# One woven stage for the recurrent branch, the projections and block-sparse attention, with tokens dealt to the cores in alternate pieces

## What was changed

- Tokens are dealt to the two cores of a pair in alternate pieces of 512. Each core lays out its sequence so that its own pieces are the odd ones of eight; the first core has a masked piece in front. Query group g then attends to 8g+8 chunks of 128 keys, 80 a head in place of 104.
- The recurrent stage, the two merges, the tables and attention (`phase_rnn`, `phase_merge(g)`, `phase_tables`, `phase_att`) go. In their place stand `phase_mix` and one `phase_merge` for both branches; small rotary tables are made in the modulation stage.
- `phase_mix` has 724 steps. Step t does one score step of head t // 80 - 1 and, by t % 10, a part of piece t // 10: the recurrent branch of channel block c, and keys, values and (in odd pieces) queries of head c. Keys, values, queries and masks are double-buffered by head. The first 80 steps have no attention, the last 84 no projections.
- Keys, queries and values are projected with the tokens' activations stationary and 128 weight columns moving. Norm and rotation run with tokens on the partitions; keys and queries are then transposed.
- The exponentials are the stationary operand of the weighted sum, and the values with a column of ones the moving one (129 columns); the result is divided, transposed and written to DRAM.
- The recurrent outputs also go to DRAM, and the merge reads both from there.
- Of the 96 casts 4 are issued in the norm stage, 68 in `phase_mix` (one each ten steps), 10 in the merge and 14 in routing.

```diff
...
+                    if g % 4 == 3:
+                        cast_weights(e, g // 4)
...
+        def phase_mix():
...
+            kT = [AR.get(BF16, [LT]) for _ in range(2)]; vb = [AR.get(BF16, [32, 130]) for _ in range(2)]
+            qT = [AR.get(BF16, [T]) for _ in range(2)]; mbT = [AR.get(BF16, [T], parts=16) for _ in range(2)]
...
+            pT = [AR.get(BF16, [512]) for _ in range(4)]
...
+            bS = [pb[0], pb[1]]; bO = [pb[2], pb[3]]; bK, bT, bX, bG = pb[4], pb[5], pbtF[0], pbtF[1]
...
+            SPAN = 80
+            END = 9 * SPAN + 4
+
+            def chunks(g):
+                c0 = 8 * g + 4
+                return [("A0", c0, 0, 512), ("A1", c0 + 1, 128, 384), ("B0", c0 + 2, 256, 256),
+                        ("B1", c0 + 3, 384, 128)] + [("P", c, 0, 512) for c in range(c0)]
+
+            steps = [(g, ci) for g in range(4) for ci in range(8 * g + 8)]
+            group_end = {7: 0, 23: 1, 47: 2, 79: 3}
...
             def own(n):
+                return 0 <= n < N and n % 2 == 1
...
             def pe(e):
+                def scores(t):
...
+                    s = bS[t % 2]
+                    q0 = g * 512
+                    qs = q0 + co
+                    e.matmul(s[:, 0:nq], lhsT=kT[w][:, kc * 128:(kc + 1) * 128], rhs=qT[w][:, qs:qs + nq], start=True, stop=False)
+                    if kind == "P":
+                        b = kc // 2
+                        m = e.matmul(s[:, 0:nq], lhsT=ident_bf[0:16, b:b + 1].to_broadcast([16, 128]), rhs=mbT[w][:, qs:qs + nq],
+                                     start=False, stop=True)
...
+                def weighted(t):
...
+                    e.wait_ge(*A.at("exp", t))
+                    end = 8 * g + 7
+                    for qt in range(co // 128, 4):
+                        m = e.matmul(bO[qt // 2][:, (qt % 2) * 129:(qt % 2) * 129 + 129],
+                                     lhsT=pT[t % 4][:, qt * 128 - co:qt * 128 - co + 128], rhs=vb[w][:, kc, 0:129],
+                                     start=(ci == 0 and qt % 2 == 0), stop=(ci == end and qt % 2 == 1))
+                    m.then_inc(*P.tick("o", t))
...
+                def project(name, n, bank, w):
+                    for j in range(4):
                         for k in range(8):
+                            m = e.matmul(bank[:, j * 128:(j + 1) * 128], lhsT=hT[:, k, tok(n, j)], rhs=w[:, k, :],
                                          start=(k == 0), stop=(k == 7))
+                    m.then_inc(*P.tick(name, n))
...
+                def channels(name, n, bank, w):
+                    for k in range(8):
+                        m = e.matmul(bank[:, :], lhsT=w[:, k, :], rhs=hT[:, k, cols(n)], start=(k == 0), stop=(k == 7))
+                    m.then_inc(*P.tick(name, n))
...
+                for t in range(-1, END):
+                    if att(t + 1):
+                        scores(t + 1)
+                    n, d = t // 10, t % 10
+                    c, j = piece(n)
...
+                            channels("x", n, bX, wx[c % 2])
...
+                    if d == 1 and fill(n):
...
+                        project("k", n, bK, wk[c % 2])
...
+                            e.wait_ge(*V.at("xb", n))
+                            project("v", n, bX, wv[c % 2])
+                    if d == 4 and own(n):
+                        if n >= 3:
+                            e.wait_ge(*V.at("gzx", n - 2))
+                        channels("gr", n, bG, wgr[c % 2])
+                    if d == 5 and fill(n):
+                        e.wait_ge(*V.at("v", n))
                         e.wait_ge(*G.at("xcb", n))
+                        e.matmul(bX[:, :], lhsT=wga[c % 2], rhs=xcb[n % 2], start=True, stop=True).then_inc(*P.tick("r", n))
...
+                        if own(n):
+                            e.wait_ge(*V.at("k96", n))
+                            project("q", n, bK, wq[c % 2])
+                    if d == 7 and fill(n):
+                        e.wait_ge(*A.at("er", n))
+                        e.matmul(bX[:, :], lhsT=wgx[c % 2], rhs=xcb[n % 2], start=True, stop=True).then_inc(*P.tick("i", n))
...
+                        for qt in range(4):
+                            m = e.transpose(bTb[:, qt * 128:(qt + 1) * 128], kbf[:, qt, :], ident_bf)
+                        m.then_inc(*P.tick("kT", n))
+                    if att(t):
+                        weighted(t)
...
             def act(e):
...
+                for t in range(-1, END):
+                    if att(t + 1):
+                        hd, g, ci, kind, kc, co, nq = where(t + 1)
+                        e.wait_ge(*P.at("s", t + 1))
+                        if t + 1 >= SPAN + 4:
+                            e.wait_ge(*P.at("o", t - 3))
+                        e.activation(out=pT[(t + 1) % 4][:, 0:nq], in_=bS[(t + 1) % 2][:, 0:nq], func=AF.Exp,
+                                     scale=SCALE).then_inc(*A.tick("exp", t + 1))
...
+                    if d == 7:
+                        if fill(n):
+                            e.wait_ge(*A.at("er", n))
+                            e.activation(out=er, in_=er, func=AF.Ln, bias=1.0).then_inc(*A.tick("er2", n))
+                        if own(n):
+                            e.wait_ge(*P.at("q", n))
+                            e.wait_ge(*V.at("kss", n))
+                            e.activation(out=sq, in_=bK[:, :], func=AF.Square).then_inc(*A.tick("qsq", n))
+                        if fill(n):
+                            e.wait_ge(*A.at("er2", n))
+                            e.activation(out=er, in_=er, func=AF.Exp, scale=-1.0).then_inc(*A.tick("r", n))
+                            if n:
+                                e.wait_ge(*V.at("h", n - 1))
+                            e.wait_ge(*A.at("r", n))
+                            e.activation(out=aa, in_=er, func=AF.Exp, scale=s1[:, c:c + 1]).then_inc(*A.tick("aa", n))
...
             def dve(e):
...
+                            m = e.reciprocal(out=rl[:, 2 * i:2 * i + 2].unsqueeze(2),
+                                             in_=bO[i][:, 0:258].rearrange("p (a b) -> p a b", a=2)[:, :, 128:129])
+                        m.then_inc(*V.tick("rl", hd, g))
+                        e.wait_ge(*V.at("rl", hd, g))
+                        for i in range(2):
+                            m = e.tensor_tensor(out=yn[:, 2 * i:2 * i + 2, :], in0=bO[i][:, 0:258].rearrange("p (a b) -> p a b", a=2)[:, :, 0:128],
+                                                in1=rl[:, 2 * i:2 * i + 2].unsqueeze(2).to_broadcast([128, 2, 128]), op=ALU.mult)
...
+                    if d == 4 and fill(n):
+                        cast_weights(e, 4 + n)
+                    if d == 4 and N <= n < N + 4:
+                        cast_weights(e, 4 + n)
...
+        def phase_merge():
...
+                    cast_weights(e, 72 + i)
...
             def pe(e):
                 for i in range(32):
...
+                    for g in range(2):
+                        for k in range(8):
+                            ins = e.matmul(bL[i % 2][g][:, :], lhsT=wgl[g][:, k, m * 128:(m + 1) * 128],
+                                           rhs=hT[:, k, (2 * pc + 1) * 512:(2 * pc + 2) * 512], start=(k == 0), stop=(k == 7))
+                        ins.then_inc(*P.tick("l", i, g))
+                        for k in range(8):
+                            ins = e.matmul(bZ[i % 2][g][:, :], lhsT=wbr[g][:, k, m * 128:(m + 1) * 128],
+                                           rhs=yp[pc % 2][g][:, k, :], start=(k == 0), stop=(k == 7))
+                        ins.then_inc(*P.tick("g", i, g))
...
+                    if t < 14:
+                        cast_weights(e, 82 + t)
...
+def own_rows(core):
+    b, h = core // 2, core % 2
+    return b, np.concatenate([np.arange((2 * g + h) * 512, (2 * g + h + 1) * 512) for g in range(4)])
...
```

More of the change, by code:

```diff
@@ L203, in act @@
                 e.activation(out=sccol, in_=ccol, func=AF.Silu).then_inc(*A.tick("silu"))
+                for w in (0, 1):
+                    e.wait_ge(*V.at("rr5", w))
+                    e.activation(out=(sn, cs)[w], in_=rr[w], func=AF.Sin).then_inc(*A.tick("sincos", w))
                 e.wait_ge(*P.at("cols", 1))
@@ new lines, in dve @@
+                for cc, ss_, k_, g_ in ((CCk, SSk, 8, 0), (CCq, SSq, 4, 2)):
+                    for half in (0, 1):
+                        lo, hi = half * 16, half * 16 + 16
+                        for pc in range(4):
+                            if g_ == 0:
+                                csl, snl = cs[:, pc * 8:pc * 8 + 8, :], sn[:, pc * 8:pc * 8 + 8, :]
+                            else:
+                                csl, snl = cs[:, pc * 8 + 4:pc * 8 + 8, :], sn[:, pc * 8 + 4:pc * 8 + 8, :]
+                            if half == 0 and pc == 0:
+                                e.wait_ge(*A.at("sincos", 1))
+                            e.tensor_tensor(out=cc[:, pc * k_:(pc + 1) * k_, lo:hi], in0=csl,
```

(80 more changed lines are left out.)

1100 lines of the change are left out of this document (500 added, 600 removed).

## What the kernel has to compute

```python
h = rms_norm(x, norm1_g) * (1.0 + sc1) + sh1                # 1024 channels
xr, gr, q, k, v, gl = split(h @ w_in)                       # 7 x 1024 columns
# recurrent branch, 8 blocks of 128 channels
xc = conv_b + sum(conv_w[i] * shift(xr, i) for i in range(4))
r = sigmoid(block(xc, w_rg_a) + b_rg_a); ig = sigmoid(block(xc, w_rg_x) + b_rg_x)
log_a = -8.0 * r * softplus(-lru_lambda); a = exp(log_a)
u = sqrt(-expm1(2 * log_a)) * ig * xc                       # factor 1 for the first token
y_rnn = scan(h_t = a_t * h_(t-1) + u_t) * gelu(gr)
# attention, 8 heads of 128; blocks of 256 keys
q, k = partial_rope(rms_norm(q)), partial_rope(rms_norm(k)) # 32 of 128 dims rotated
gate = q . mean(k of a block); sel = top 3 past blocks
y_att = softmax(own block causal + selected blocks) @ v
mixed = sum_g(sigmoid(gl_g + b_gate_g) * (branch_g @ w_branch_g)) @ w_out
x = x + g1 * mixed
x = x + g2 * moe_ffn(...)                                   # top 4 of 32 experts
```

## The kernel as it stood

| | |
|---|---|
| measured time, median of 3 runs | 5379.63 us (5375.2 to 5399.81) |
| span of the profiled execution, slowest core | 5361.6 us |
| spans of the eight cores | 5254.3 to 5361.6 us |
| TensorE matmul busy | 3580.8 us (67%) |
| VectorE busy | 2061.8 us (38%) |
| ScalarE busy | 1725.6 us (32%) |
| GpSimd busy | 1078.8 us (20%) |
| DMA queue that carries the weights, share of 16 engines | 55.5% |
| mean granted TensorE clock, slowest core | 0.796 |

### One profiled run, no edit

How to read it: one execution, slowest core, us unless ns; L and a number is a source line. 1 busy time by engine, 2 the same in 40 slices (tenths; PEclk the granted TensorE clock), 3 DMA queues, 4 the chain that set the end, 5 groups by cost and what they waited for, 6 DMA issues and landing times.

```text
span 5361.6 us, 54611 instructions; the slowest of 8 cores (5254.3 to 5361.6 us)
## 1 busy us (share of the span) xinstructions
PE 3580.8 (67%) x16403; PEld 1568.3 (29%) x16403; DVE 2061.8 (38%) x3618; ACT 1725.6 (32%) x2896; POOL 1078.8 (20%) x1032
## 2 busy tenths in 40 slices
PE   5543334328477969687887869844438678798987
PEld 5411111103223233232323232322214334344443
DVE  1354345332523141323313140333335445566654
ACT  2554445431333434343434334111102112222221
POOL 0033223220000000000000000013334334344443
PEclk9866666669778879697968777966659889899998
DMA  5794253010799967647492900122258898767696
GB/s 168 201 113 79 51 90 64 0 24 12 84 111 108 112 98 79 96 52 100 50 132 41 121 1 1 32 86 84 81 217 240 246 267 232 209 173 224 168 276 171
DMA packets 139338, 629.00 MB, mean 117 GB/s; under 512 B 66896, under 2 KB 79568, under 8 KB 119856
## 3 DMA queue, kind: packets, MB, share of 16 engines
q0 software_dynamic: 122624, 585.76, 55.5%
q1 hardware_dynamic: 12048, 27.16, 1.5%
q10 hardware_dynamic: 4384, 12.58, 0.8%
HBM read 1224.88 MB, written 279.72 MB: 281 GB/s over the span
## 4 chain that ended last, share of the span: by engine, by line
PE 42%; DVE 16%; DMA 15%; issue 10%; ACT 9%; POOL 6%; DVEq 1%; ACTq 0%; another core or an unknown queue 0%; POOLq 0%; SPq 0%
DMA out<-arena 7%; PE pl L899 5%; PE pg L850 5%; DMA arena<-xg_scr,xidx_sb 4%; PE pg L847 4%; PE py L901 4%; PE pg L1482 3%; PE pl L1490 3%; PE py L1471 3%; PE py L821 2%; PE pg L629 2%; PE pl L633 2%; DVE arena L537 2%; POOL arena L586 2%; POOL arena L588 1%
## 5 line engine op out<-in xcount | busy, mean ns | idle before, releaser
L955 ACT ACTIVATE arena<-pg 128x512 bf16<-128x512 f32 (+1 forms) x832 | 473.0, 572 | 649.2 <-PE pg L850 463.5
L1016 DVE RECIPROCAL arena<-py 128x512 f32<-128x512 f32 x32 | 107.4, 3357 | 964.1 <-PE py L901 964.1
L1471 PE MATMUL py<-arena 128*128 128x512 bf16 x1520 | 375.6, 404 | 5.7 <-ACT arena L1510 5.2
L899 PE MATMUL pl<-arena 128*128 128x512 bf16 (+1 forms) x832 | 345.7, 416 | 43.6 <-ACT arena L955 39.9
L847 PE MATMUL pg<-arena 128*128 128x512 bf16 (+1 forms) x832 | 349.6, 420 | 30.5 <-ACT arena L955 21.7
L1482 PE MATMUL pg<-arena 128*128 128x512 bf16 x1520 | 346.8, 382 | 32.3 <-ACT arena L1504 16.0
L784 POOL DMA_DIRECT2D arena<-w_in x24 | 21.4, 906 | 1688.7 <-PE pg L798 1270.3
L901 PE MATMUL py<-arena 128*128 128x512 bf16 (+1 forms) x832 | 345.6, 415 | 0.0
L1490 PE MATMUL pl<-arena 128*128 128x512 bf16 x1520 | 343.6, 379 | 0.0
L850 PE MATMUL pg<-arena 16*128 16x512 bf16 x704 | 301.1, 428 | 0.0
L821 PE MATMUL py<-arena 128*32 128x512 f32 x192 | 127.8, 754 | 243.8 <-DVE arena L1002 243.8
(11 more groups left out here) (304 smaller groups left out, 6370.9 us busy)
## 6 DMA issues: line engine op xcount, KB each, us to landing
wupb_scr<-w_up POOLq DMA_DIRECT2D x64, 2048.0 KB, 58.7
wdnb_scr<-w_down POOLq DMA_DIRECT2D x32, 2048.0 KB, 91.1
arena<-ada_w POOLq DMA_DIRECT2D x16, 1024.0 KB, 6.7
arena<-x_own SPq DMA_DIRECT2D x24, 512.0 KB, 4.3
arena<-w_in POOLq DMA_DIRECT2D x8, 1024.0 KB, 13.0
out<-arena POOLq DMA_DIRECT2D x16, 512.0 KB, 3.0
arena<-w_in POOLq DMA_DIRECT2D x24, 256.0 KB, 6.3
arena<-ada_w ACTq DMA_DIRECT2D x2, 2048.0 KB, 12.7
```

The costliest lines, as they stand in the source:

```text
L899: e.matmul(pb[2 + g4 % 2][:, co:co + nq], lhsT=vb_[:, kc, :], rhs=pT[ci % 3][:, 0:nq], start=(ci == 0), stop=(ci == len(ch) - 1))
L955: e.activation(out=pT[ci % 3][:, 0:nq], in_=pb[ci % 2][:, 0:nq], func=AF.Exp, scale=SCALE).then_inc(*A.tick("exp", n))
L1471: m = e.matmul(py[:, nb * 512:(nb + 1) * 512], lhsT=aT[:, k, :], rhs=wd(t, k, nb * 512), start=(k == 0), stop=(k == 7))
```

## Forecast, written ahead of the run

Pieces were taken as bound by engines tied to each other, TensorE the busiest. Mix stage 1600 us, merge 260 and casts 40 turn 3225 into about 1900, so 5380 - 1325 = 4055; predicted 4050 us, 8 in 10 between 3840 and 4320.

## Measured

New time over old: 0.771, so faster.

The changed kernel takes 4155.9 us against 5399.8 us for the kernel before on the same chip; the ratio is 0.771, with a 95% interval of 0.767 to 0.775, so it is faster by 23%. The span of the profiled execution is 4154.3 us against 5361.6.

The account below looks back on a forecast made before the run.

Parts of the forecast that it names:

- The recurrent stage is bound by no engine: Recurrent stage before the change, 961 us: TensorE is busy 344 us of it, VectorE 402, ScalarE 445.
- 24 of 104 attention steps a head fewer: Attention: the change removes 24 of 104 score steps a head; no separate time was given.
- A woven piece of ten steps at 24.5 us: Mix stage: recurrent work and projections inside ten attention steps take 24.5 us; 56 such pieces make 1370 us.
- engines bound to each other within two steps and uneven steps: Mix stage: engines tied within two steps and differing heavy steps put a piece at 24.5 us, above TensorE's about 19.
- The eight pieces without attention at 135 us: Start of the mix stage: eight pieces without attention take about 135 us.
- The last 84 steps at 97 us: End of the mix stage: the last 84 steps, at some 1.15 us each, take 97 us.
- One cast a piece fits, barely: Mix stage: a cast's transfer takes 17 us, so one cast fits in each piece of 24.5 us, barely.
- Casts put into the norm, the merge and routing, 40 us: Outside the mix stage: casts put into the norm, the merge and the routing stage add 40 us.
- One merge of the same matmuls at 260 us: After the mix stage: one merge, with the same matmuls as the two before, takes 260 us.
- The cheaper weighted sum: Attention steps in the mix stage: scores and weighted values take about 0.65 us of TensorE a step, an estimate.
- The strongest way to the other side: Mix stage: waits among five engines make pieces serial at low clock, 46 us each, about 5400 us; chance of slower 0.01.

## Review

### Why the prediction was right, and the two terms that were not

The forecast was 4050 us, between 3840 and 4320; 4155.9 us were measured. The direction, the size and the stage that pays were right. Two terms of the sum were mis-sized, both where casts of the expert weights stand beside loads and stores: the stages outside the mix stage, and its attention-only tail.

The main cause of the gain is that streams of work that stood in stages of their own now share one order of small steps. With exactly the same work issued per head as a pass of pieces and then a pass of attention steps, the kernel took 4618 to 4674 us against 4144 to 4156 us woven, and the recurrent branch, a stage of 936 us before, costs 412 us among the projections (3969 against 3557 us with and without its arithmetic).

- **The recurrent stage is bound by no engine, attention's projections wait for short chains, and laid into the attention steps they cost far less than in stages of their own: right in the amount, and the reason is shown in part.** Laying attention into the pieces is worth the 495 us between those two kernels; the stage itself grew by 492. The prediction saw only waits that are filled. The traces show a second way: attention's steps alone, in passes of their own, were granted 0.50 of the clock, 1.51 us a step, where the woven part was granted 0.87. At the higher clock such a step takes about 0.9 us, so by an estimate from these rows up to some 380 of the 495 us are clock kept and not waits filled; no run separates the two. The 495 us stand for the kernel before as well, whose attention steps, alone too, cost the same 1.5 us each. This line of its trace is one pass of them (start:end, us, then busy time of each engine, granted clock, DMA share, GB/s):

```profile
1725.00:1883.00 158.00, 135.88 (x461) 39.51 (x460) 23.68 (x46) 61.61 (x108) 0.00 (x0) 0.78 1.01 110
```

  A second part of the same kind lies inside the pieces. The recurrent branch was a stage of 936 us from its first matmul (266) to the first merge's (1202). Among the projections it costs 412 us, measured as 3969 against 3557 us with and without its arithmetic, with nearly all casts taken out so that the transfers set no floor. That is some 520 us more. Alone it kept no engine busy for half of its stage (ScalarE, the busiest, 445 of 961 us).
- **24 of 104 attention steps a head fewer: right.** Putting 24 back, behind the pieces, cost 243 to 281 us.
- **A woven piece of ten steps at 24.5 us, 56 of them 1370 us: right, 23.3 and 1305 us.** Its parts were right too: TensorE is busy 18.7 us of a piece (1049 / 56; 19 forecast), ScalarE 13.0 (14 to 15) and VectorE 10.8 (12). The reason given for the rest, engines bound to each other within two steps and uneven steps, is supported and not isolated. The woven part took the same 1305 us with the DMA engines at 9% and at 58 to 94%, and with TensorE busy 74 us longer (though that kernel was granted 0.91 of the clock in place of 0.87). TensorE is still the nearest limit: its six costliest groups of matmuls make up 53% of the chain that ended last through the woven part. The rest holds waits such as this one. These are lines of the changed kernel's timeline (start us, us, what, idle before and its releaser):

```profile
1304.48 0.60 ACT L680 ACTIVATE arena<-pg 128x512 bf16<-128x512 f32 x1 [4.79 <-PE pg L542]
1304.56 2.47 DVE L834 SCALAR_TENSOR_TENSOR arena<-arena 128x512 f32<-128x512 f32 x3
1306.95 0.41 DVE L841 COPY arena<-py 16x512 bf16<-16x512 bf16 x1
...
1307.61 0.59 PE L610 MATMUL py<-arena 128*128 128x128 bf16 x4 [3.29 <-DVE arena L841]
1307.99 3.40 PE L572 MATMUL py<-arena 128*128 128x128 bf16 x32
...
1312.31 0.60 ACT L680 ACTIVATE arena<-pg 128x512 bf16<-128x512 f32 x1 [7.23 <-PE pg L542]
```

  The copy of the mask (L841) stands on VectorE behind 2.47 us of convolution. TensorE waits 3.29 us for it before it transposes attention's result (L610), then runs a projection of 3.4 us (the same 32 matmuls take 1.96 us at the higher clock, at 1319 us), and ScalarE gets its next scores 7.2 us late. A better order of such waits might shorten a piece; that was not tried.
- **The eight pieces without attention at 135 us: right, 131.**
- **The last 84 steps at 97 us, 1.15 us a step: wrong, 131 us.** 27 us of them are one wait for a store of attention's result behind casts. With almost no casts the tail took 105 us, 1.25 us a step.
- **One cast a piece fits, barely: right.** Without the recurrent arithmetic the transfers alone set 21.2 us a piece, 2 us under the woven 23.3. With one and a half casts a piece the stage became a stage of transfers, 28.7 us a piece, and the kernel took 4386 to 4433 us.
- **Casts put into the norm, the merge and routing, 40 us: wrong, 158 us.** This is the term that failed most. With the casts of one expert alone, 3 of 96, the kernel took 3954 to 3969 us, 187 us less: the norm's stage was 67 us shorter, the merge 54 and routing 37, and the tail 26. The 40 us came without a working that asks which loads stand behind a cast. In the norm four casts cost 67 us, 17 each, near the 18.2 us that such a cast takes to land; in the merge ten cost 54 and in routing fourteen cost 37. A load of x that took 4 us before took up to 25 right behind a cast, and the norm has two buffers, so each load is issued one tile ahead. With 158 in place of 40 the forecast's sum of 4055 would have been 4173 us; the woven part, 65 us under its term, the tail, 34 over, and the eight pieces without attention, 4 under, bring it to about 4140. The Trainium skill, "DMA: Bandwidth & Descriptors", section "Issuing engines are not separate DMA queues", says that DMAs issued by ScalarE, SyncE or GpSimd run on the same 16 DMA engines and interleave. By that rule a load from another queue is not spared; the trace agrees (4 against 25 us).
- **One merge of the same matmuls at 260 us: near.** It took 245 us up to routing's first matmul with nearly no casts, and 299 with ten casts beside it.
- **The cheaper weighted sum: counted in the forecast's 0.65 us a step, and worth nothing that was measured.** With values stationary, two matmuls of 512 columns and a reciprocal of 3.4 us, the kernel took 4131 us in one run, no more than with the exponentials stationary. In the woven part TensorE was busy 7% longer (1123 against 1049 us), was granted 0.91 in place of 0.87 of its clock, and the 1305 us stayed.
- **The strongest way to the other side, pieces of 46 us made serial by waits among five engines, did not come.** Even with nothing woven, the stage took 2059 us, 32 us a piece with its ten attention steps. The 5400 us given for it do not follow from the forecast's own sum, in which 56 pieces of 46 us make 5263.

Roughly added from these runs: 495 us from weaving attention, some 520 from the recurrent branch inside the projections' pieces, 243 to 281 from fewer steps, and 187 lost to casts outside the woven part. That makes 1070 to 1110 of the 1208 us of the two spans. The rest holds the tables, a stage of 90 us before, whose time was not isolated; the parts were measured in kernels of different composition and need not add exactly. A second reading is of the same size: the kernel with attention not woven was already some 700 us faster than the kernel before (ratio 0.872), where the other parts in this sum make 580 to 610.

### What to carry to other kernels

Stages in which every engine is half idle are worth laying into one order of small steps, when their data do not depend on each other: in this case that gave some four times what the removed work gave (495 and 520 us against 243 to 281). Look at the granted clock of each stretch as well as at its idle time, as here a dense stretch alone was granted 0.50 where the mixed one was granted 0.87. Before moving background transfers, find out which loads near them have little slack; here a cast cost nothing where the compute set the pace and weights were loaded a head ahead (1305 us with and without casts), and about its full length where a load had one tile of lead (17 us each in the norm). When an engine or the DMA engines reach 100% in an ablation, its time is a floor and not a price: remove the floor, then repeat the ablation.

### What the runs showed of the hardware that was not expected

- Attention steps alone, with the exponentials stationary, ran at a granted clock of 0.50 (the lower level, 1.2 GHz) in the kernel that ran pieces and attention in turn, with TensorE busy 102.8 of 108 us. The woven stretches, busy 80%, were granted 0.87. In the tails, which are attention alone, the clock was 0.51 to 0.71 in five kernels and, with the values stationary, 0.82; in the kernel before, with the values stationary too, attention's steps were granted 0.78. The Trainium skill, "TensorE: Matmul & The Clock Gate", section "What's actually happening", gives the idle state as the one with the lower clock and says that activity releases it. Here the busiest stretch had the lowest clock, and the measurement decides. That the form of the matmuls is the reason is suggested by these rows and not shown, and why it would matter stays open.
- In the mix stage the DMA engines at a share of 1.0 moved 113 to 115 GB/s of casts and small loads, in the changed kernel and four of its variants alike. A cast of 2 MB of output with its piece's weights and stores took 21.2 us there, against a DMA share of 0.58 to 0.94 in the woven kernel at 23.3 us.
- The recurrent branch's arithmetic cost 115 us with all casts in place, where the transfers set a floor, and 412 us with almost none.
- A plain load of 512 KB on another queue took 20 to 25 us right behind a cast of 2 MB of output, and 3 to 10 us otherwise.
